# Rotary embedding of the first layer: other half of the partitions read by VectorE, one row per stripe from stripe 8 on

## What was changed

The matrix `swap`, the swap matmuls and their semaphore `rope_pe` are gone. VectorE makes the product with the sines in two instructions, each of which reads one half of the partitions of the row and writes the other half of `rope_t`; the table of sines is stored with its halves exchanged to match. The rotary embedding is now spread over eight gaps of one row each, behind stripes 8 to 15, so that there are 20 gaps and two loop bodies of four stripes ahead of them in place of three. Gaps 4 to 15 of before keep their places and their work.

```diff
-    c["rope_sin"] = np.concatenate([-np.sin(ang), np.sin(ang)])
-    swap = np.zeros((128, 128))
-    swap[(np.arange(128) + 64) % 128, np.arange(128)] = 1.0
-    c["swap"] = swap
+    c["rope_sin"] = np.concatenate([np.sin(ang), -np.sin(ang)])
...
-EARLY = ["mean_h", "rope_cos", "rope_sin", "swap", "decay", "qdec", "kdec", "decay_s", "qdec_s", "kdec_s", "seq_of"]
+EARLY = ["mean_h", "rope_cos", "rope_sin", "decay", "qdec", "kdec", "decay_s", "qdec_s", "kdec_s", "seq_of"]
...
-        GAPS = 16
+        ROPE = 8
+        GAPS = ROPE + 12
...
-            def rope_gap(n):                                     # TensorE
-                if n >= 2:
-                    pe.wait_ge(RD.sem, RD.at("sin", n - 2))
-                for h in range(2):
-                    mm = pe.matmul(ps[:, 4 + 2 * (n % 2) + h, 0:HT], K["swap"], big[:, n, h * HT:(h + 1) * HT],
-                                   start=True, stop=True)
-                mm.then_inc(rope_pe, 1)
...
             def retention_gap(g):                                # TensorE
-                if g == 0:
-                    pe.wait_ge(early_in, 16)
-                    pe.wait_ge(freed[0], 4)
-                    pe.wait_ge(freed[1], 4)
-                if g < 4:
-                    rope_gap(2 * g)
-                    rope_gap(2 * g + 1)
-                elif g < 12:
+                g -= ROPE - 4
+                if 4 <= g < 12:
                     if g == 4:
+                        pe.wait_ge(early_in, 16)
                         pe.wait_ge(consts_in, 32)
...
             def retention_gap(g):                                # ScalarE
+                g -= ROPE - 4
                 if g == 4:
...
             def rope_gap(n):                                     # VectorE
-                ve.wait_ge(rope_pe, n + 1)
                 if n:
                     ve.wait_ge(RD.sem, RD.at("add", n - 1))
-                ve.tensor_tensor(half(rope_t), ps[:, 4 + 2 * (n % 2):6 + 2 * (n % 2), 0:HT], half(K["rope_sin"]),
-                                 ALU.mult).then_inc(RD.sem, 1)
+                for to, of in ((slice(0, 64), slice(64, 128)), (slice(64, 128), slice(0, 64))):
+                    op = ve.tensor_tensor(rope_t[to, :], big[of, n, :], K["rope_sin"][of, :], ALU.mult)
+                op.then_inc(RD.sem, 1)
+                ve.wait_ge(RD.sem, RD.at("sin", n))
                 ve.tensor_tensor(big[:, n, :], big[:, n, :], K["rope_cos"], ALU.mult).then_inc(RD.sem, 1)
...
             def retention_gap(g):                                # VectorE
...
-                if g < 4:
-                    rope_gap(2 * g)
-                    rope_gap(2 * g + 1)
-                elif g < 12:
+                if g < ROPE:
+                    rope_gap(g)
+                    return
+                g -= ROPE - 4
+                if g < 12:
```

More of the change, by code:

```diff
@@ L323, in pset @@
             return ps[:, 2 * s:2 * s + 2, 0:HT]
-        rope_pe = sem("rope_pe")
         RD = Steps(sem("rope_dve"), ["sin", "cos", "add"])
```

## The computation

```python
def rope(x, pos):
    half = x.shape[-1] // 2
    inv = ROPE_BASE ** (-jnp.arange(half, dtype=jnp.float32) / half)
    ang = pos.astype(jnp.float32)[:, None] * inv
    cos = jnp.cos(ang)[None, :, None, :]
    sin = jnp.sin(ang)[None, :, None, :]
    x1, x2 = x[..., :half], x[..., half:]
    return jnp.concatenate([x1 * cos - x2 * sin, x1 * sin + x2 * cos], axis=-1)

def even_mixer(x, pos, conv_hist, ret_state, w_in, conv_w, conv_b, gn_g, w_out):
    ...
    h, gate_b, gate_c, q, k, v, g = _split(x @ w_in, EVEN_SPLITS)
    ...
    q = rope(q.reshape(b, t, RET_HEADS, RET_DK).astype(f32), pos) * (RET_DK ** -0.5)
    k = rope(k.reshape(b, t, RET_HEADS, RET_DK).astype(f32), pos)
    v = v.reshape(b, t, RET_HEADS, RET_DV).astype(f32)
    log_gamma = jnp.log1p(-jnp.exp2(-5.0 - jnp.arange(RET_HEADS, dtype=f32)))
    o, ret_state = retention(q, k, v, ret_state.astype(f32), log_gamma)
```

## Where the time went without the edit

| | before |
|---|---|
| median of 3 runs, us | 1909.44 |
| span of the profiled execution, us | 1913.2 |
| TensorE matmul busy, us (share) | 1778.6 (93%) |
| VectorE busy, us (share) | 985.1 (51%) |
| ScalarE busy, us (share) | 689.6 (36%) |
| GpSimd busy, us (share) | 369.9 (19%) |
| TensorE's share of the chain that ended last | 83% |
| VectorE's share of that chain | 9% |
| mean granted clock, share of full speed | 0.959 |

### One profiled run, no edit

The page is one execution under the profiler, slowest core; times in us unless marked ns, Lnnn a source line. Parts: engine busy times, 40 slices in busy tenths (PEclk is TensorE's granted clock), DMA queues, the critical chain, the costliest instruction groups (busy, mean ns, idle before and its releaser), DMA issues.

```text
span 1913.2 us, 34978 instructions
## 1 busy us (share of the span) xinstructions
PE 1778.6 (93%) x13058; PEld 1600.7 (84%) x13058; DVE 985.1 (51%) x1476; ACT 689.6 (36%) x1212; POOL 369.9 (19%) x580
## 2 busy tenths in 40 slices
PE   8999998999999997997888899898978999999996
PEld 8999787999999997996555666575668899999996
DVE  3355567444443435224888663645634644444434
ACT  3222123333332223223777644443433333333222
POOL 0006233000000221001000244445514000000121
PEclk9999788999999998997999899999999899999998
DMA  7211031222223222241000187868742222222231
GB/s 276 88 67 56 34 114 52 89 88 88 88 85 94 85 90 99 86 133 55 1 1 1 52 290 230 296 191 274 258 146 75 71 88 88 88 88 87 81 91 47
DMA packets 89324, 206.17 MB, mean 108 GB/s; under 512 B 13289, under 2 KB 50698, under 8 KB 88466
## 3 DMA queue, kind: packets, MB, share of 16 engines
q1 hardware_dynamic: 71426, 145.00, 23.1%
q0 software_dynamic: 16800, 54.76, 8.4%
q10 hardware_dynamic: 1008, 5.16, 0.7%
HBM read 188.10 MB, written 16.76 MB: 107 GB/s over the span
## 4 chain that ended last, share of the span: by engine, by line
PE 83%; DVE 9%; ACT 3%; issue 2%; DMA 1%; SPq 1%; DVEq 0%; ACTq 0%; POOL 0%; POOLq 0%
PE ps L1341 62%; PE ps L706 3%; PE ps L707 3%; PE ps L818 2%; PE ps L650 2%; PE ps L636 2%; PE ps L709 2%; PE ps L710 1%; DVE rest L1053 1%; DMA slots<-in_slc_v 1%; SPq L490 1%; DVE slots L1987 1%; DVE slots L1068 1%; PE ps L1386 1%; PE ps L626 1%
## 5 line engine op out<-in xcount | busy, mean ns | idle before, releaser
L1341 PE MATMUL ps<-x_parts,piece_parts 128*128 128x272 f32 x6528 | 846.6, 293 | 38.3 <-DVE x_parts L1991 30.1
L1341 PEld LDWEIGHTS ps<-x_parts,piece_parts 128*128 128x128 f32 x6528 | 838.5, 192 | 47.0 <-issue 29.0
L1757 DVE TENSOR_TENSOR piece_parts<-ring,piece_parts 128x1024 fp32r<-128x1024 f32 (+1 forms) x200 | 243.8, 1219 | 613.0 <-ACT piece_parts L1579 613.0
L1579 ACT ACTIVATE piece_parts<-ring 128x1024 fp32r<-128x1024 f32 (+1 forms) x200 | 208.6, 1043 | 591.2 <-PE ps L1341 572.9
L1341 PE MATMUL ps<-big_parts,piece_parts 128*128 128x272 f32 x2176 | 336.4, 291 | 6.4 <-DVE big_parts L1206 6.4
L1341 PEld LDWEIGHTS ps<-big_parts,piece_parts 128*128 128x128 f32 x2176 | 298.9, 191 | 8.5 <-issue 8.1
L1341 PE MATMUL ps<-hidden_parts,piece_parts 128*128 128x272 f32 x704 | 145.2, 288 | 0.0
L920 ACT ACTIVATE chunk_hi<-slots 128x512 fp32r<-128x512 f32 x128 | 78.8, 627 | 154.2 <-PE ps L709 154.1
L1092 DVE TENSOR_TENSOR slots_low<-slots,chunk_hi 128x512 fp32r<-128x512 f32 x128 | 86.3, 690 | 69.8 <-ACT chunk_hi L920 69.4
L2130 POOL COPY slots<-slots 128x2 f32 (+1 forms) x44 | 21.6, 490 | 463.1 <-ACT slots L1717 463.1
L1341 PEld LDWEIGHTS ps<-hidden_parts,piece_parts 128*128 128x128 f32 x704 | 110.6, 188 | 0.0
(11 more groups left out here) (313 smaller groups left out, 1978.6 us busy)
## 6 DMA issues: line engine op xcount, KB each, us to landing
ring<-in_w_up SPq DMA_DIRECT2D x88, 512.0 KB, 3.4
ring<-in_w_in SPq DMA_DIRECT2D x48, 512.0 KB, 3.4
ring<-in_w_down SPq DMA_DIRECT2D x32, 512.0 KB, 3.5
slots<-in_cmp_k SPq DMA_DIRECT2D x128, 128.0 KB, 4.4
slots<-in_cmp_v POOLq DMA_DIRECT2D x128, 128.0 KB, 2.6
slots<-in_slc_k SPq DMA_DIRECT2D x128, 128.0 KB, 3.1
slots<-in_slc_v POOLq DMA_DIRECT2D x96, 128.0 KB, 4.4
ring<-in_w_out SPq DMA_DIRECT2D x16, 512.0 KB, 3.4
```

Of the source, the lines that this page charges most:

```text
L1341: mm = pe.matmul(ps[:, 2 * psum_set + h, 0:HT], split[:, slot % 2, w_part, k * 128:(k + 1) * 128], rhs(k)[v_part][:, h * HT:(h + 1) * HT], ...
L1579: act.activation(split[:, s % 2, 0, 0:size], raw[s][:, 0:size], ACT.Copy).then_inc(w_hi, 1)
L1757: ve.tensor_tensor(split[:, s % 2, 1, 0:size], raw[s][:, 0:size], as_f32(split[:, s % 2, 0, 0:size]), ALU.subtract).then_inc(w_lo, 1)
```

## On the chip

The kernel needs nearly the same time, 0.26% less.

| | before | after |
|---|---|---|
| median, us (20 runs each) | 1913.18 | 1908.97 |
| range of the runs, us | 1908.84 to 1921.42 | 1905.37 to 1913.48 |
| span of the profiled execution, us | 1913.2 | 1908.9 |
| TensorE matmul busy, us | 1778.6 | 1778.3 |
| VectorE busy, us | 985.1 | 992.3 |

The ratio is 0.9974 with a 95% interval of 0.9964 to 0.9983: the change makes the kernel 5.0 us faster (3.3 to 6.9 us); the two medians differ by 4.2 us. The profiled execution of the changed kernel took 1910.6 us by the device clock, its span 1908.9 us; its granted clock is at the low end for this kernel, whose mean over the 20 runs is 0.957. The kernel before was timed again beside it, and its median over 20 runs is 3.7 us above that of the first three runs.

The account below looks back on a forecast made before the run. The prediction took TensorE to bound the kernel where the change acts: 1909.4 us less 7.3 us for four removed gaps of swap matmuls, nothing added for VectorE or clock, gave 1902.1 us, range 1898.0 to 1906.3.

Parts of the forecast that it names:

- TensorE bounds the stage: Up to the projection's end TensorE runs almost without a break; removing four rotary gaps of 1.83 us saves 7.3 us.
- A multiply of 64 partitions: In VectorE's rotary rows, each half multiply takes 0.72 us, no shorter on fewer partitions; a row costs 2.9 us.
- stay ahead of the stripes: In the projection VectorE has at most 4.9 us of work per 6.01 us stripe, so weights' low parts come in time.
- move 7.3 us earlier as a block: The retention's gaps keep their places relative to the stripes and so start 7.3 us earlier together.
- The base of the sum: Time of the whole kernel before, from which the gain was subtracted: 1909.4 us.
- The clock was named as what could change the sum: TensorE's granted clock, at the projection's end and later pauses, could shift the sum a few us either way.
- the fall at the end of the projection: Where small matmuls fill the gaps, the granted clock falls from 1.00 to 0.54 within five microseconds.
- The prediction's way to a slower kernel: Low clock covers some 18 us more TensorE work, losing 9 us, ending at 1911 us; slower by over 0.2%: chance 0.03.

Follow-up runs that it names:

- first pair of traces: Profiled executions of the kernel before and of the unaltered changed kernel at its first timing: spans 1913.2 us and 1908.9 us; that timing's ratio 0.9974.
- third timing: The changed kernel unaltered, timed a third time against the kernel before: ratio 0.9974 (0.9960 to 0.9987).

## Afterwards

### Why the prediction had the right sign and the wrong time

The main cause of the measured gain is what was forecast: the 16 swap matmuls on TensorE (32 in the records, two for each), 7.3 us of a chain on which TensorE has no pause, are gone. With the matmuls put back into the changed kernel, results unused, it took 7.6 us more (1916.07 us against 1908.48 us); with each of them issued twice in the kernel before, that kernel took 7.4 us more. The kernel is only 5.0 us faster (ratio 0.9974, three times), because spreading the rotary embedding over stripes 8 to 15 costs 2.7 us by itself: with nothing but that placement (and the four more stripes that have to be unrolled for it), swap still on TensorE, the kernel took 1.0014 times the time before (1.0001 to 1.0026), and so did the changed kernel with the swap matmuls put back (1.0014, 1.0001 to 1.0027). Each interval only just leaves out 1. What carries this is that two kernels on two chips agree, and that the 7.3 us of the chain and the 7.4 us of the doubled matmuls, measured without that placement, exceed the gain of 5.0 us by about as much.

Step by step:

- TensorE bounds the stage and loses four pieces of 1.83 us. Right. In the changed kernel 17 stripes run in one piece, and the retention starts at 113.10 us in place of 120.64 us.
- A multiply of 64 partitions was put at 0.72 us, like one of 128. Right: 720 ns against 726 ns. The Trainium skill, "VectorE: DVE Perf Modes", in its section on the TRN2 errata, gives (N + 151) / 0.96 ns for an fp32 add of N elements a partition; for N = 544 that is an estimate of 724 ns, and this trace agrees with 720 ns.
- VectorE was said to stay ahead of the stripes with 4.9 us of work in 6.01 us. Right for the splits, which are always in time. Nearly right for the retention: the eighth row ends 0.25 us too late for it, which the prediction had not looked at. That this wait is the tight one is shown by VectorE making two rows behind each of stripes 12 to 15: TensorE then waits 7.28 us for the last row, finds its clock at 0.50 to 0.55 behind the wait, which costs 2.5 us more, and the kernel is slower than before (1.0018).
- The work behind was said to move 7.3 us earlier as a block. This is the step that failed in the mechanism. It holds to the first normalization (7.4 us earlier), and 3.1 us are lost in the 1608 us behind it in the first pair of traces. The sum had no term for the placement, and the runs make it 2.7 us.
- The base of the sum, which is the term with the larger error, was 1909.4 us, the median of three runs that lay within 0.5 us of each other. Twenty runs of the same kernel lie between 1908.8 and 1921.4 us with a median of 1913.18 us. Of the 6.9 us by which the forecast of 1902.1 us missed 1908.97 us, 3.7 us are this base; the other 3.1 us are the 7.3 us of the sum less the 4.2 us between the medians. From a base of 1913.18 us the same sum gives 1905.9 us, which still misses by 3.1 us. The range, 1898.0 to 1906.3 us, was as narrow as if the three runs had shown the whole spread.
- The clock was named as what could change the sum by a few us, and the sum put it at nothing. It is what carried the loss in the first pair: over the end of the sample tokens' attention the granted clock was 0.87 where it had been 0.93, and 64 matmuls took 8.86 us (clock 0.81) where they had taken 7.17 us (clock 1.00). As the fall at the end of the projection had moved 7.3 us with the work, it was not there that the loss arose. The prediction's way to a slower kernel, 9 us lost at the low clock, is of this kind, and too large: by the estimate below the changed kernel loses at most 2.6 us more.

The clock differs over all runs, not in one pair alone. Its mean is 0.9584 over 82 executions of the kernel before, 0.9569 over the 44 of the changed kernel, and 0.9570 over the 24 of the two kernels that have the placement and the swap matmuls. An estimate of what this can cost at most, as if no low clock fell into a pause, is each span times the missing share: 79.6 us before, 82.2 us in the changed kernel, 82.4 us in the two others. What is left of the span is 1832.9, 1825.3 and 1832.8 us: by this estimate the change takes 7.6 us of work away and gives 2.6 us back to the low clock, and the placement adds 2.8 us at the low clock and no work. The cost may be less, because a low clock in a pause costs nothing: among the 82 executions of the kernel before, 0.001 of clock goes with 0.7 us of time, and by that the 0.0015 are worth 1 us.

The traces show where the loss arises. Measured at the start of the same matmul, the changed kernel's first trace is 7.5 us ahead of the kernel before at 838 us (in the time of the kernel before) and 4.3 us ahead from 1517 us to the end. The kernel with nothing but the placement is 2.7 us ahead and then 4.0 us behind. The three other kernels whose rotary embedding lies behind stripes 12 to 15 (each swap matmul doubled, four more stripes unrolled, two rows per stripe on VectorE) change their distance by less than 0.5 us between the two points. Between them begin 11 of the 17 stretches that the kernel before spends at 1.2 GHz.

What stays open is why the placement costs time so far behind itself. The seven profiled executions with one row per stripe from stripe 8 take 1607.6 to 1613.9 us from the first normalization to the end (mean 1610.8 us); the four with the rotary embedding behind stripes 12 to 15 take 1607.3 to 1608.0 us. Those stages have the same instructions in all of them. The slowest of the seven, the kernel with nothing but the placement, has a mean clock of 0.959 in its traced execution, as the kernel before has, so the mean clock does not account for each execution. It is not the size of the tensor of early constants (0.9980 with the swap matrix kept, unused), nor the semaphores' numbers (0.9974 with the old semaphore kept too), nor VectorE's halves, which one of the two kernels at 1.0014 does not have. Four more stripes unrolled and nothing else gave 1.0001 (0.9989 to 1.0013), so that a part of the 2.7 us can still be theirs. Eleven executions, with 6.3 us between the fastest and the slowest of the seven, are few. No kernel held TensorE's clock the same over these stages, so this was not tried.

### What to carry to other kernels

Work that another engine can do inside its idle time is worth to a TensorE-bound stage what it took on TensorE (7.3 us here), if it is spread so that the last piece is done when its reader comes: one row per stripe cost 0.25 us of waiting, two rows per stripe 7.28 us and 2.5 us more at the low clock behind the wait. Check the deadline of the reader, not the busy share. Count also what the new order itself may cost: here 2.7 us, far behind the changed stage. Where an expected gain is a few us in 1900, time the kernel before as often as the new one, and look for the gain at a fixed point of both traces behind the changed stage, and again at the end.

### What the runs showed of the hardware

The time to the second stripe differs between executions although the instructions ahead of it are the same. The start of the kernel in two-microsecond stretches, before and then the changed kernel in its third timing; the first bracket is the number of matmuls:

```profile
10.00:12.00 2.00, 2.00 (x11) 2.00 (x10) 2.00 (x4) 1.83 (x4) 0.00 (x0) 1.00 1.02 417
12.00:14.00 2.00, 2.00 (x11) 2.00 (x10) 1.68 (x4) 1.64 (x3) 0.00 (x0) 1.00 1.04 424
14.00:16.00 2.00, 2.00 (x17) 2.00 (x16) 0.96 (x1) 0.00 (x0) 0.00 (x0) 1.00 1.05 415
```

```profile
10.00:12.00 2.00, 2.00 (x14) 2.00 (x14) 2.00 (x4) 1.86 (x4) 0.00 (x0) 1.00 1.01 408
12.00:14.00 2.00, 2.00 (x18) 2.00 (x17) 1.68 (x3) 1.38 (x2) 0.00 (x0) 1.00 1.03 422
```

TensorE reaches 17 to 18 matmuls in 2 us from 14 us on in one and from 12 us on in the other, though it began at about the same time; the clock column reads 1.00 from the start in both and does not show it. It is worth about 1 us: the first 13 stripes took 81.17 us in this trace of the kernel before and 80.15 to 80.30 us in four of the other kernels. The Trainium skill, "TensorE: Matmul & The Clock Gate", section "What's actually happening", says that the chip watches TensorE's activity on a grid of time that does not start anew with the kernel, so that the moment of the rise varies from run to run; by that the two traces agree.

The 64 upper partitions can be read and the 64 lower ones written, and the other way round, at no price: 718 to 722 ns for all 16 half multiplies, beside 726 ns for the multiply of all 128 partitions.
